# Experts by pairs of 32-token blocks on two column groups, with the weight chunks in the outer loop

## The diff under test

- An expert's tokens are taken as pairs of blocks (64 tokens, two column groups of 64, each group 512 output columns in two PSUM banks) and, where an odd block is left, that block as before on four column groups (`rest`).
- Gate-up runs chunk by chunk: two chunks are used for all of the expert's tokens, then the next two.
- The down weights are released in two halves: the first after the first half of the steps (`y_half`), the second after all. The last expert's down weights use the common slot too.
- Rows are gathered for expert e+2 during expert e, into one of two buffers. A pair's result is scattered in one transfer of 128 half rows.
- Gates are no longer carried with the rows; they are multiplied in when the four results of a token are summed at the end.
- The PE program of the experts is a loop over 16 iterations of two experts, where it was 32 experts written out.

The core of the diff:

```diff
-                    if kind == "dn" and c == 0:
-                        sp.wait_ge(y_done, q + 1)
+                    if kind == "dn" and c % 2 == 0:
+                        sp.wait_ge(y_done if c else y_half, q)
                         sp.sem_inc(slot_free, 1)
...
-            sp.wait_ge(gu_done, q)
+            sp.wait_ge(y_half, q)
             sp.sem_inc(slot_free, 1)
             for c in range(4):
-                sp.dma_start(dn_last[:, 2 * c:2 * c + 2, :],
-                             w_dn_v[NE - 1][:, 2 * c:2 * c + 2, :]).then_inc(dn_last_loaded[c], 16)
+                if c == 2:
+                    sp.wait_ge(y_done, q)
+                    sp.sem_inc(slot_free, 1)
+                sp.wait_ge(dn_loaded[c], (NE - 1) * 16)
+                dn_chunk(NE - 1, c)
...
-            def gather(b, n_idx, count=None):
+            def gather(s, n_idx, count=None):
 
                 pool.wait_ge(idx_ready, n_idx)
-                touch(NB)
+                pool.sem_inc(pool_touched, 1)
                 def rows_of(n_rows):
                     pool.indirect_dma_start(
-                        out=xg[0:n_rows, :], out_offset=None, in_=xn_dram,
-                        in_offset=bass.IndirectOffsetOnAxis(ap=idx_src[0:n_rows, b:b + 1], axis=0),
-                        bounds_check=S - 1, oob_is_err=False).then_inc(gathered, 16)
+                        out=xg[0:n_rows, s, :], out_offset=None, in_=xn_dram,
+                        in_offset=bass.IndirectOffsetOnAxis(ap=idx_src[0:n_rows, s:s + 1], axis=0),
+                        bounds_check=S - 1, oob_is_err=False).then_inc(gathered[s], 16)
                 if count is None:
                     rows_of(BLK)
...
             pool.wait_ge(counts_set, 1)
-            first_count = pool.value_load(counts_i[0:1, 0:1], min_val=0, max_val=S)
-            gather(0, 1, first_count)
+            for e in range(2):
+                gather(e, e + 1, pool.value_load(counts_i[0:1, e:e + 1], min_val=0, max_val=S))
...
+                    u = pool.value_load(counts_i[0:1, bass.ds(e + U_AT, 1)], min_val=0, max_val=2 * NE)
+                    u_next = pool.value_load(counts_i[0:1, bass.ds(e + (U_AT + 1), 1)], min_val=0, max_val=2 * NE)
+                    rest = pool.value_load(counts_i[0:1, bass.ds(e + C_AT, 1)], min_val=0, max_val=1)
+                    count = pool_count(e)
+                    gather(s, it * 2 + (s + 3), pool_count(e + 2))
+                    with pool.If(count > HB):
+                        scatter(s, 0, u + 2)
+                    with pool.If(count > 3 * HB):
+                        scatter(s, 1, u_next + 1)
+                    with pool.If(rest > 0):
+                        scatter(s, 2, u_next + 1)
...
+                    take_parts(s, it * 2 + (s + 3))
+                    token_ids(s)
+                    hot(it * 2 + (s + 3))
+                    dve.wait_ge(scattered[0], a * 16 + 16)
+                    dve.wait_ge(scattered[1], z * 16 + 16)
+                    take_rows(1 - s, it * 2 + (s + 2))
                     select_bias(1 - s, it * 2 + (s + 1))
-                    glu(0, q)
-                    for b in range(1, NB):
-                        with dve.If(count > HB * b):
-                            clamp(b, q + b)
-                            take_act(b - 1, q + (b - 1))
-                            glu(b, q + b)
-                    dve.wait_ge(scattered[0], e * 16 + 16)
-                    for b in range(1, NB):
-                        dve.wait_ge(scattered[b], d[b - 1] * 16 + 16)
-                    take_rows(1 - s, it * 2 + (s + 2))
-                    take_x(1 - s, it * 2 + (s + 2))
-                    with dve.If(count <= HB):
-                        take_act(0, q)
-                    for b in range(1, NB - 1):
-                        with dve.If(count > HB * b):
-                            with dve.If(count <= HB * (b + 1)):
-                                take_act(b, q + b)
-                    with dve.If(count > HB * (NB - 1)):
-                        take_act(NB - 1, q + (NB - 1))
-                    hot(it * 2 + (s + 2))
+                    with dve.If(count > HB):
+                        clamp(0, q + 1)
+                        glu(0, q + 1)
+                        clamp(1, q + 2)
+                        take_act(0, q + 1)
+                        glu(1, q + 2)
+                    with dve.If(rest > 0):
+                        clamp(2, q_next)
+                        glu(2, q_next)
+                    with dve.If(count > 3 * HB):
+                        clamp(2, q + 3)
+                        glu(2, q + 3)
+                        clamp(3, q + 4)
+                    take_x(it * 2 + (s + 2))
+                    with dve.If(count > HB):
+                        take_act(1, q + 2)
+                    with dve.If(count > 3 * HB):
+                        glu(3, q + 4)
+                        take_act(2, q + 3)
+                        take_act(3, q + 4)
+                    with dve.If(rest > 0):
+                        take_act(2, q_next)
...
-                    add = V.tensor_tensor(x2_sb[:, i, :], x2_sb[:, i, :], ys_sb[:, i, k, :], ALU.add)
+                    add = V.scalar_tensor_tensor(x2_sb[:, i, :], ys_sb[:, i, k, :], gate4[:, i, k:k + 1],
+                                                 x2_sb[:, i, :], ALU.mult, ALU.add)
...
-            def gate_up(slot, s, b, q, n_loaded=None):
-
...
+            def pair_up(slot, s, first, g):
+
+                for c in range(2):
+                    bank = first // HB + c
+                    for j in ((-1,) if g == 0 else ()) + (2 * g, 2 * g + 1):
+                        src = two_ways(bias_parts[:, 0:2 * F] if j < 0 else gu_slot[slot][:, j, :])
+                        for r in range(2):
+                            at = 2 * SUB * c + SUB * r
+                            mm = MM(two_ways(ps[PAIR * r:PAIR * r + PAIR, bank, :]),
+                                    bias_sel[:, s, :] if j < 0 else xe_t[:, j, first:first + PAIR],
+                                    src[:, :, at:at + SUB], start=(j < 0), stop=(j == KT - 1))
+                    mm.then_inc(gu_part[g] if g < 3 else gu_done, 1)
+
+            def rest_up(slot, s, g):
+
+                for j in ((-1,) if g == 0 else ()) + (2 * g, 2 * g + 1):
+                    src = two_ways(bias_parts[:, 0:2 * F] if j < 0 else gu_slot[slot][:, j, :])
                     for r in range(NB):
-                        mm = MM(ps[HB * r:HB * r + HB, b % 2, :].rearrange("p (a c) -> p a c", a=2),
-                                bias_sel[:, s, :] if j < 0 else xe_t[:, s, j, HB * b:HB * b + HB],
+                        mm = MM(two_ways(ps[HB * r:HB * r + HB, 2, :]),
+                                bias_sel[:, s, 0:HB] if j < 0 else xe_t[:, j, PAIR:PAIR + HB],
                                 src[:, :, SUB * r:SUB * r + SUB], start=(j < 0), stop=(j == KT - 1))
-                    if j % 2 and 0 < j < KT - 1:
-                        mm.then_inc(gu_part[j // 2], 1)
-                mm.then_inc(gu_done, 1)
...
+            def pair_down(s, u, steps, n):
+
+                pe.wait_ge(actt_ready, n)
+                out = ps[:, 4 + u, :]
+                if steps[0] == 0:
+                    for r in range(2):
+                        MM(out[PAIR * r:PAIR * r + PAIR, :], bias_sel[:, s, :],
+                           bias_parts[:, 2 * F + 2 * SUB * r:2 * F + 2 * SUB * r + 2 * SUB], start=True, stop=False)
+                for k in steps:
+                    c, w, a = k // 4, k // 2 % 2, k % 2
+                    for r in range(2):
+                        mm = MM(out[PAIR * r:PAIR * r + PAIR, :], act_t[:, 2 * u + c, a, PAIR * w:PAIR * w + PAIR],
+                                dn_slot[:, k, 2 * SUB * r:2 * SUB * r + 2 * SUB], start=False, stop=(k == FT - 1))
+                        if k % 4 == 3:
+                            mm.then_inc(y_half if k == 3 else y_done, 1)
+
...
-            def expert(e, q, count, dn=dn_slot, dn_sems=dn_loaded, n_dn=None):
-                it, s = divmod(e, 2)
-                slot = 1 - s
-                pe.wait_ge(xe_ready, e + 1)
-                gate_up(slot, s, 0, q, it * 16 + 16)
-                pe.wait_ge(yr_ready, q + 1)
-                sum_indices(e + 1, e + 2)
-                for b in range(1, NB):
-                    with pe.If(count > HB * b):
-                        gate_up(slot, s, b, q + b)
-                        turn_act(b - 1, q + (b - 1))
-
-                spread_parts(e + 2)
-                turn_x(e + 2)
-                q_next = blocks_before(e + 1)
-                count_next = tokens_of(e + 1) if e + 1 < NE else None
-                with pe.If(count <= HB):
-                    turn_act(0, q)
-                for b in range(1, NB - 1):
-                    with pe.If(count > HB * b):
-                        with pe.If(count <= HB * (b + 1)):
-                            turn_act(b, q + b)
-                with pe.If(count > HB * (NB - 1)):
```

(165 more changed lines are left out.)

436 lines of the change are left out of this document (204 added, 232 removed).

## What the kernel has to compute

```python
logits = (hf @ router_w + router_b).astype(jnp.float32)
top_vals, top_idx = lax.top_k(logits, TOP_K)
gates = jax.nn.softmax(top_vals, axis=-1)
...
def step(acc, blk):
    rows, rgate, e = blk
    xs = hf[rows]
    gu = xs @ w_gu[e] + b_gu[e]                       # 1024 -> 2048
    gate = jnp.minimum(gu[:, :D_FF], SWIGLU_LIMIT)
    up = jnp.clip(gu[:, D_FF:], -SWIGLU_LIMIT, SWIGLU_LIMIT)
    glu = gate * jax.nn.sigmoid(SWIGLU_ALPHA * gate)
    y = ((up + 1.0) * glu) @ w_down[e] + b_down[e]    # 1024 -> 1024
    acc = acc.at[rows].add(y.astype(jnp.float32) * rgate[:, None])
    return acc, None
```

## Baseline

| | before |
|---|---|
| median of three runs | 1460.39 us |
| the profiled execution, its own time | 1460.87 us |
| span of the profile | 1459.1 us |
| PE busy | 1209.9 us (83%) |
| DVE, ACT, POOL busy | 377.1, 161.2, 216.6 us |
| DMA moved | 455.73 MB, 312 GB/s over the span |
| TensorE clock granted, mean | 0.913 |

### Profiler output for the unedited kernel

The page is one execution under the profiler, slowest core; times in us unless marked ns, Lnnn a source line. Parts: engine busy times, 40 slices in busy tenths (PEclk is TensorE's granted clock), DMA queues, the critical chain, the costliest instruction groups (busy, mean ns, idle before and its releaser), DMA issues.

```text
span 1459.1 us, 31719 instructions
## 1 busy us (share of the span) xinstructions
PE 1209.9 (83%) x11967; PEld 513.3 (35%) x11968; DVE 377.1 (26%) x1153; ACT 161.2 (11%) x369; POOL 216.6 (15%) x356
## 2 busy tenths in 40 slices
PE   7998797699589798899776788988787997989870
PEld 3444443243233333333323324333332342434330
DVE  3216512522122212212212213121111211212136
ACT  2115500001000001000100000000000000000001
POOL 1634200111011001001101001011100011011012
PEclk9999998799799989889989889998998999989995
DMA  9300471396999999997899989999999689998906
GB/s 331 109 8 0 192 325 66 132 356 262 406 388 352 401 373 371 410 365 291 325 395 361 415 337 384 387 362 399 404 402 409 262 335 412 367 389 339 372 27 271
DMA packets 91155, 455.73 MB, mean 312 GB/s; under 512 B 11157, under 2 KB 11238, under 8 KB 58122
## 3 DMA queue, kind: packets, MB, share of 16 engines
q1 hardware_dynamic: 80928, 430.47, 74.6%
q0 software_dynamic: 7376, 17.06, 3.3%
q10 hardware_dynamic: 2682, 5.54, 1.1%
HBM read 442.00 MB, written 16.38 MB: 314 GB/s over the span
## 4 chain that ended last, share of the span: by engine, by line
issue 68%; PE 13%; POOL 7%; POOLq 4%; DVE 4%; ACT 2%; DMA 1%; ACTq 0%; SPq 0%; DVEq 0%
PE ps L1328 4%; PE ps L1469 4%; POOL ys_dram L641 4%; POOL shared L626 2%; PE ps L1342 2%; POOL small L618 1%; POOLq L659 1%; POOLq L658 1%; POOLq L657 1%; ACT gu_slot_a L751 1%; PE ps L1407 1%; DMA gu_slot_a<-ys_dram 1%; DVE gu_slot_b L1280 1%; DVE small L961 1%; DVE gu_slot_a L973 0%
## 5 line engine op out<-in xcount | busy, mean ns | idle before, releaser
L1522 PE MATMUL ps<-gu_slot_a,shared 128*32 128x512 f32 x2624 | 304.2, 610 | 9.4 <-issue 9.4
L1551 PE MATMUL ps<-dn_slot,shared 128*32 128x256 f32 x4736 | 301.9, 415 | 0.0
L1522 PE MATMUL ps<-gu_slot_b,shared 128*32 128x512 f32 x2304 | 265.8, 610 | 3.5 <-issue 3.5
L1551 PEld LDWEIGHTS ps<-dn_slot,shared 128*32 128x32 f32 x4736 | 163.4, 120 | 118.9 <-issue 36.7
L618 POOL TENSOR_TENSOR small<-small 128x1 f32<-128x1 f32 x111 | 20.8, 187 | 963.8 <-ACT shared L806 674.8
L1522 PEld LDWEIGHTS ps<-gu_slot_a,shared 128*32 128x32 f32 x2624 | 84.8, 112 | 201.1 <-issue 196.9
L1061 DVE TENSOR_SCALAR small<-ps 128x1 f32<-128x1 f32 x33 | 5.2, 159 | 578.9 <-PE ps L1496 578.6
L1522 PEld LDWEIGHTS ps<-gu_slot_b,shared 128*32 128x32 f32 x2304 | 73.3, 113 | 172.3 <-issue 168.8
L800 ACT ACTIVATE shared<-shared 128x256 f32<-128x256 f32 x77 | 32.1, 417 | 597.9 <-DVE shared L1090 597.9
L1090 DVE TENSOR_SCALAR shared<-ps 128x256 f32<-128x256 f32 x77 | 32.4, 421 | 230.5 <-PE ps L1522 230.5
L806 ACT ACTIVATE shared<-ps,small 128x256 f32<-128x256 f32 x77 | 36.5, 473 | 435.2 <-PE ps L1551 435.2
(11 more groups left out here) (232 smaller groups left out, 830.6 us busy)
## 6 DMA issues: line engine op xcount, KB each, us to landing
gu_slot_b<-in_w_gate_up SPq DMA_DIRECT2D x128, 1024.0 KB, 7.8
gu_slot_a<-in_w_gate_up SPq DMA_DIRECT2D x128, 1024.0 KB, 8.0
dn_slot<-in_w_down SPq DMA_DIRECT2D x124, 1024.0 KB, 8.0
gu_slot_b<-in_w_in SPq DMA_DIRECT2D x4, 2048.0 KB, 17.6
gu_slot_a<-ys_dram SPq DMA_DIRECT2D x8, 1024.0 KB, 11.7
dn_slot<-in_w_out SPq DMA_DIRECT2D x1, 4096.0 KB, 33.5
gu_slot_b<-in_w_down SPq DMA_DIRECT2D x4, 1024.0 KB, 10.8
shared<-in_x SPq DMA_DIRECT2D x4, 512.0 KB, 6.7
```

The lines of the kernel that those rows point to most:

```text
L1522: mm = MM(ps[HB * r:HB * r + HB, b % 2, :].rearrange("p (a c) -> p a c", a=2), bias_sel[:, s, :] if j < 0 else xe_t[:, s, j, HB * b:HB * b ...
L1551: mm = MM(ps[HB * r:HB * r + HB, 4 + b % 2, SUB:2 * SUB], act_t[b][:, a, HB * c:HB * c + HB], dn[:, 2 * c + a, SUB * r:SUB * r + SUB], sta ...
```

## Forecast, written ahead of the run

Among the experts PE and DMA were taken to limit by turns: 1210 us against a DMA bound of 1019 us. Of the 191 us between, some 125 us would come back: 1460 - 125 = 1335 us, range 1280 to 1400.

## Measured

Faster: a run takes 6.1% less time than it did.

The kernel after takes 1371.09 us (median of 4 runs, 1369.43 to 1372.17) beside 1460.03 us for the kernel before (median of 4 runs, 1455.75 to 1466.59). The ratio is 0.9386, with a 95% interval of 0.935 to 0.9423: 88.9 us less.

What follows compares the result with a forecast made beforehand.

Steps and rivals of the forecast that it cites:

- Chunks come free from the first quarter of an expert on: In the experts' gate-up: weight chunks free earlier, so loads wait less; main part of some 125 us, no size of its own.
- After the last chunk arrives only a quarter is left: In the experts' gate-up: once the last weight chunk lands, only a quarter of gate-up remains; no size of its own.
- Down weights by halves: In the experts' down product: weight chunks come free half by half, letting loads go on earlier; no size of its own.
- Rows an expert earlier: At the experts' gather: rows come an expert earlier, against PE waits such as 8.08 us; no size of its own.
- The matmul time itself should stay: PE products in the experts: two groups of 64 carry the same columns as two passes over four of 32; unchanged time.
- Of 191 us above the DMA bound two thirds back: Expert stretch: 1210 us against 1019 us at 411 GB/s; some 125 us regained, random block counts and one down slot keep the rest.
- Gates moved to the end, smaller tables and larger scatters are a few us: Side changes to gates, tables and scatters: together a few us in sum.
- The way to slower, a looped PE program: Experts: looped, branching PE program, with two other costs, over 4.5 us per expert, giving 1479 us; slower by over 1%: 0.07.
- The other two costs named there: Per expert: activation chain behind the last chunks and wait for scatters ahead of the clamps; with the loop over 4.5 us.

## Review

### Why the prediction was right in the time and wrong in the mechanism

**The main cause.** In the kernel before PE stood still between blocks for reasons of its own, for gathered rows and, as the packets below show, for code; such stops held up the loads, since the slots come free by PE's work. What in the change took them away was not taken apart (see "What stays open"). Between 390 and 1300 us the stops on "issue" (idle time of PE that ends with nothing that the profile shows) made 87.4 us and those on rows 39.1 us, together 126.5 us, and the loads ran at 372 GB/s. After the change they make 35.2 us at 403 GB/s, and PE waits for weights instead. Where an edit of the kernel after (old order of gate-up, with a second copy of one block's code) brought the stops back, as 153 us of "issue", by a PE loop 272 instructions longer, the loads fell to 366 GB/s and the kernel took 1473.4 us. The same passes in a loop without the extra copy took 1363.4 us, with 37 us of such stops at 405 GB/s.

One stop of the kernel before shows what they are: at 742.2 us a one-block expert ends its down product and PE skips the code of three more blocks. The next expert's chunks had been issued by 727.6 us with 8.2 us to landing, its rows were transposed at 734.7 us, yet its first product began at 746.9. In these 4.7 us the instruction queue moved one packet. That holds for all the long ones: between 390 and 1300 us twelve stops on "issue" lasted over 2.5 us, 49 us in all, and in each of them an instruction packet began, while a stretch of 4 us taken anywhere in this window holds one about half of the time. The kernel after moves none in the window and still has four stops over 2.5 us, 13.7 us in all, so not all "issue" is code. Behind the four-block expert that ended at 715.1 us, where no block is skipped, the next product followed at once; behind some three-block experts, where one block is skipped, there are gaps of 1.3 and 2.4 us. The Trainium skill, page "Runtime: NRT & Kernel Launch", section "Instruction fetch mechanics", says that code is fetched ahead only in sequence, in 16 KiB blocks, and that a taken branch beyond the window costs a fetch; the trace agrees, with 157 packets of 16 KB and one in each of the twelve stops.

**"Chunks come free from the first quarter of an expert on": wrong as a cause.** This was the prediction's main reason. With the refill held back until three quarters of gate-up were done, the kernel took 1372.2 us, and with the old order altogether (each pass through all eight chunks) 1363.4 us. The loader does fall behind in a four-block expert (275 GB/s before). The prediction read the stops of 8.08 and 4.75 us in the one-block expert behind it as the bill for the held chunks, but the next expert's chunks had landed by 735.4 us, ahead of the second stop. In this kernel such stops in the small experts come from rows and code.

**"After the last chunk arrives only a quarter is left": wrong.** In the kernel after, gate-up has no break over 0.2 us in any of the 32 experts; most take 15.0 us for two blocks and 22.8 us for three. So the last chunk is never what it waits for. What PE waits for is the down slot, 45.1 us between 390 and 1300 us.

**"Down weights by halves": right, small.** Undoing it alone gave 1379.9 us (1376.9 to 1384.6) beside 1369.6 us (1368.9 to 1372.2) for the kernel with only the gather put back, timed together with it.

**"Rows an expert earlier": half right.** Issuing the gather behind the scatters changed nothing (1369.6 us, against 1371.1 without that edit). The waits for rows are gone (39.1 us before, none of note after), and in every experiment the row numbers were ready an expert ahead. No run undid that, so its share is open.

**"The matmul time itself should stay": right.** 32 records on two column groups took 7.09 us where 64 on four took 7.04, and over the whole kernel the gate-up products were busy 572.3 us, where it was 570.0. The down products fell from 312.7 to 301.4 us; some of them run slow behind a stop, as the 5.69 us of the one-block expert before, in a stretch with a granted clock of 0.63, against 3.63 us at 1.00.

**"Of 191 us above the DMA bound two thirds back": the size was off, and the time came out near by luck.** The 191 us counted the stretch from 190 to 390 us, where the loads ran as slowly in one kernel as in the other, 243 GB/s before and 238 after. From 390 to 1400 us the kernel before moved 366 GB/s x 1010 us = 370 MB, which at 411 GB/s is 899 us: 111 us of room, not 191. The gain was 89 us, all of it behind 390 us, since by then the kernel after had issued two chunks fewer than the kernel before. Two thirds of the wrong room gave 125 us and 1335 us. The room was smaller and the share recovered higher, 89 of 111 us, so two errors partly cancelled, and 1371 us fell inside the range, 36 us above the forecast, without the mechanism that the forecast was built on.

**"Gates moved to the end, smaller tables and larger scatters are a few us": only the gates are settled.** The time behind the last expert stayed at 44 us with the multiplication in it, and the first expert's products began at 274.2 us instead of 272.4. The scatters fell from 77 to 45, and their share was not taken apart.

**The way to slower, a looped PE program: not taken, but near.** Written out, the kernel took 1374.9 us against 1371.1 in the loop, not timed together; with order, gather and down release undone, 1384.2 against 1373.9. But a loop longer by one copy of one block took 1473.4 us beside 1454.9 for the kernel before (ratio 1.0118). The other two costs named there stayed small for PE: between 390 and 1300 us it waited 6.4 us for activations; for scatters VectorE waited 34.5 us, and no wait of PE is put down to them.

**What stays open.** With the order of gate-up, the issue of the gather, the release of the down slot and the loop undone together, 1384.2 us stand against 1457.6. The 73 us between belong to what is left: pairs of blocks, which nearly halve PE's products (11967 records before, 6498 after), row numbers an expert ahead, larger scatters, gates at the end. The traces name code and rows as what PE no longer waits for: between 390 and 1300 us "issue" fell from 87 us before to 27 us in that kernel, and rows from 39.1 to 2.3 us. That kernel still moves 83 instruction packets there, where the kernel before moved 118, so its code comes in with fewer and shorter stops; that pairs shorten what a branch skips would explain it, but is not shown. How much of the gain each of these is worth was not measured, and rows and code can't be told apart cleanly: in ten of the thirteen row waits over 1.25 us of the kernel before an instruction packet began too.

### What to carry to other kernels

An engine that runs data-dependent blocks should be read by its "issue" gaps and by the packets of the instruction queue: a gap behind skipped blocks, or at each return of a loop, with all data landed and an instruction packet inside it, is probably code being fetched, and in a kernel bound by loads it costs the loader too. The packets of a whole run do not tell it: the kernel after with its PE program written out moved 106 and took 1374.9 us, the one with the longer loop 151 and took 1473.4. When an experiment undoes one part, compare the instruction packets as well; here an edit that lengthened a loop cost 110 us that had nothing to do with what it was meant to test. And take the room above a bandwidth bound only from the stretch in which the loads could have run.

### What the hardware showed that was not expected

- A PE loop over two experts moved no instruction packet at all between 390 and 1300 us; with 272 instructions more it moved 114 in the same stretch and stopped for about 8 us in each turn. The Trainium skill, page "Runtime: NRT & Kernel Launch", section "Instruction fetch mechanics", gives PE room for 2048 instructions but describes a queue refilled in sequence that keeps nothing; here the measurement decides: the shorter loop is not fetched again.
- A stop of PE costs more than its own length. In the kernel with the longer loop PE worked at a granted clock of 1.00 (2.4 GHz), stood 8.14 us, and in the next 4 us the granted clock was 0.50 (1.2 GHz): eight gate-up records took 3.63 us there, 1.89 us ahead of the stop. Its 6498 records were busy 1199.3 us at a mean clock of 0.91, and the same number in the kernel with the short loop and the old order 1171.9 us at 0.94.
- ScalarE now switches tables for every copy of a down result: 90 loads of 1283 ns in the experts, 115 us, against 16 before. ACT busy rose from 161 to 245 us, and PE did not wait for ScalarE between 390 and 1300 us. The Trainium skill, page "ScalarE: Activation LUTs", section "What ACT_TABLE_LOAD costs", has the same 1283 ns for a load.
